# A 31-tap convolution shared out between TensorE, VectorE and GpSimd

**Profiler page.** How to read it: one execution, slowest core, us unless ns; L and a number is a source line. 1 busy time by engine, 2 the same in 40 slices (tenths; PEclk the granted TensorE clock), 3 DMA queues, 4 the chain that set the end, 5 groups by cost and what they waited for, 6 DMA issues and landing times.

```text
span 1060.2 us, 19711 instructions
## 1 busy us (share of the span) xinstructions
PE 949.7 (90%) x8522; PEld 860.9 (81%) x8522; DVE 537.6 (51%) x619; ACT 452.4 (43%) x588; POOL 57.8 (5%) x34
## 2 busy tenths in 40 slices
PE   3998999988899999995988978999878969999996
PEld 1996887777699999884977868998767769999885
DVE  3341454448467778536445575234554454555543
ACT  4332445443365555434544333133444354344332
POOL 1000000000000000004000110342000000000000
PEclk9995899998989999997999999999989979999999
DMA  8750322243534555553513220222433325554540
GB/s 306 244 168 37 120 80 80 80 142 137 176 117 164 195 167 189 198 190 108 193 68 121 81 82 3 82 81 84 155 106 113 120 100 178 184 193 164 193 158 40
DMA packets 20930, 143.00 MB, mean 135 GB/s; under 512 B 2447, under 2 KB 2491, under 8 KB 4609
## 3 DMA queue, kind: packets, MB, share of 16 engines
q1 hardware_dynamic: 18720, 134.23, 36.5%
q0 software_dynamic: 2000, 6.74, 1.8%
q10 hardware_dynamic: 144, 1.05, 0.3%
HBM read 140.94 MB, written 1.07 MB: 134 GB/s over the span
## 4 chain that ended last, share of the span: by engine, by line
PE 79%; DVE 11%; ACT 7%; issue 2%; DMA 1%; SPq 0%; ACTq 0%; DVEq 0%
PE ps L1366 21%; PE ps L1368 21%; PE ps L1367 21%; PE ps L1664 3%; PE ps L1604 2%; DVE w_lo L814 2%; ACT w_hi L423 2%; PE ps L1477 2%; PE ps L1394 2%; PE ps L1487 1%; ACT sc L508 1%; DMA x<-in_x 1%; PE ps L1508 1%; ACT xn L436 1%; DVE xn L1280 1%
## 5 line engine op out<-in xcount | busy, mean ns | idle before, releaser
L814 DVE TENSOR_TENSOR w_lo<-raw,w_hi 128x2048 fp32r<-128x2048 f32 x118 | 270.2, 2290 | 227.8 <-ACT w_hi L423 227.8
L1366 PE MATMUL ps<-hT_hi,w_hi 128*128 128x256 f32 x1304 | 378.0, 290 | 5.4 <-DVE w_lo L814 5.4
L1367 PE MATMUL ps<-hT_lo,w_hi 128*128 128x256 f32 x1304 | 372.8, 286 | 0.0
L1368 PE MATMUL ps<-hT_hi,w_lo 128*128 128x256 f32 x1304 | 372.5, 286 | 0.0
L423 ACT ACTIVATE w_hi<-raw 128x2048 fp32r<-128x2048 f32 x126 | 240.6, 1910 | 148.1 <-PE ps L1368 147.5
L1366 PEld LDWEIGHTS ps<-hT_hi,w_hi 128*128 128x128 f32 x1304 | 254.7, 195 | 12.3 <-issue 10.7
L1367 PEld LDWEIGHTS ps<-hT_lo,w_hi 128*128 128x128 f32 x1304 | 254.5, 195 | 0.2
L1368 PEld LDWEIGHTS ps<-hT_hi,w_lo 128*128 128x128 f32 x1304 | 254.2, 195 | 0.0
L1366 PE MATMUL ps<-w_hi,hT_hi 128*128 128x256 f32 (+2 forms) x208 | 72.0, 346 | 6.9 <-DVE hT_lo L867 6.9
L1394 PE MATMUL ps<-masks,xn 128*128 128x128 f32 x96 | 22.4, 409 | 57.9 <-DVE xn L851 47.6
L1367 PE MATMUL ps<-w_lo,hT_hi 128*128 128x256 f32 (+2 forms) x208 | 70.6, 339 | 0.0
(11 more groups left out here) (277 smaller groups left out, 1045.6 us busy)
## 6 DMA issues: line engine op xcount, KB each, us to landing
raw<-in_weights SPq DMA_DIRECT2D x126, 1024.0 KB, 4.9
row_gain<-in_rows_vec POOLq DMA_DIRECT2D x4, 512.0 KB, 4.3
bias<-bias_scratch POOLq DMA_DIRECT2D x1, 1536.0 KB, 10.9
masks<-in_masks ACTq DMA_DIRECT2D x1, 1025.5 KB, 7.5
x<-in_x SPq DMA_DIRECT2D x2, 512.0 KB, 7.9
xn<-in_mem POOLq DMA_DIRECT2D x2, 512.0 KB, 4.3
out<-x SPq DMA_DIRECT2D x2, 512.0 KB, 2.6
bias<-bias_scratch POOLq DMA_DIRECT2D x1, 768.0 KB, 7.5
```

The lines of the kernel that those rows point to most:

```text
L814: V.tensor_tensor(w_lo[:, n % SPLIT, :], raw[:, n % RAW, :], w_hi[:, n % SPLIT, :].bitcast(F32), ALU.subtract).then_inc(sems["lo_ready"], 1)
L1366: mm(dst, left[0], right[0], start=first, stop=False)
L1367: mm(dst, left[0], right[1], start=False, stop=False)
L1368: return mm(dst, left[1], right[0], start=False, stop=last)
```

**Starting point.**

| | before |
|---|---|
| median of three runs | 1061.7 us (1059.21 to 1063.88) |
| profiled execution | 1061.98 us, span 1060.2 us |
| busy: TensorE / VectorE / ScalarE / GpSimd | 949.7 / 537.6 / 452.4 / 57.8 us |
| chain that ended last | TensorE 79%, VectorE 11%, ScalarE 7% |
| VectorE's weight splits (128 x 2048), each | 2290 ns, 118 of them |
| GpSimd's weight splits (128 x 2048), each | 4565 ns, 8 of them |

**Reference program.**

```python
def conformer_conv(u, conv_w, conv_b, ln_g, ln_b):      # u: (1, 256, 1024), D_CONV = 512, 31 taps
    h = u[..., :D_CONV] * jax.nn.sigmoid(u[..., D_CONV:])
    h = lax.conv_general_dilated(
        h, conv_w[:, None, :], window_strides=(1,), padding=[(CONV_WIDTH_2 - 1, 0)],
        dimension_numbers=("NWC", "WIO", "NWC"), feature_group_count=D_CONV) + conv_b
    h = layer_norm(h, ln_g, ln_b)
    return jax.nn.silu(h)
...
        p = h @ w_in_first
        y_conv = conformer_conv(p[..., :2 * D_CONV], conv_w[i], conv_b[i], conv_ln_g[i], conv_ln_b[i])
        y_rwkv, v_first = rwkv7_mix(p[..., 2 * D_CONV:], mu, w0[i], w_up[i], ...)
```

**Modification.** TensorE convolves only tiles 0 and 1, once, behind unit 7. Tile 2 is summed on VectorE in two accumulators (even taps in `cacc`, odd taps in `odd_taps`), some pairs of taps behind each of units 2 to 8 by `TAP_PLAN`. Tile 3 is summed on GpSimd, four taps to an instruction of 128 x 1024, each instruction waiting for the one before. The slabs are reordered so that tiles 2 and 3 of `glu` are ready behind unit 2, tiles 0 and 1 behind unit 6. GpSimd builds diagonals for two tiles, not four.

```diff
-IN2 = {"lora": 0, "gate": (1, 5), "value": (2, 6), "k": (3, 4), "r": (7, 8), "v": (9, 10)}
+IN2 = {"lora": 0, "gate": (5, 1), "value": (6, 2), "k": (3, 4), "r": (7, 8), "v": (9, 10)}
...
+            def pool_taps():
+
+                pool.wait_ge(sems["lora_out"], 3)
+                u = FIRST_UNIT["in2"] + IN2["value"][1]
+                pool.wait_ge(out_freed[u % 2], u // 2 + 1)
+                step = Steps(pool, sems["pool_step"])
+                t = 3
+                for tap in range(0, TAPS, 4):
+                    count = min(4, TAPS - tap)
+                    one = glu[:, t, tap:tap + T]
+                    shifted = bass.AP(one.tensor, one.offset, [one.ap[0], [1, count], [1, T]])
+                    col = VEC["tap"] + 4 * tap + t
+                    taps = vec[:, col:col + 4 * count - 3:4].unsqueeze(2).broadcast_to([P, count, T])
+                    dst = tap_prod if tap else tap_sum
+                    if tap:
+                        step.settle()
+                    step.do(nc.gpsimd.tensor_tensor(dst[:, 0:count, :], shifted, taps, ALU.mult))
+                    if tap:
+                        step.settle()
+                        step.do(nc.gpsimd.tensor_tensor(tap_sum[:, 0:count, :], tap_sum[:, 0:count, :], tap_prod[:, 0:count, :],
+                                                        ALU.add))
+                step.settle()
+                step.do(nc.gpsimd.tensor_tensor(tap_prod[:, 0:2, :], tap_sum[:, 0:2, :], tap_sum[:, 2:4, :], ALU.add))
+                step.settle()
+                step.do(nc.gpsimd.tensor_tensor(tap_sum[:, 0, :], tap_prod[:, 0, :], tap_prod[:, 1, :], ALU.add))
+                step.settle()
+                nc.gpsimd.tensor_scalar(cacc[:, t, :], tap_sum[:, 0, :], vec[:, VEC["conv_b"] + t:VEC["conv_b"] + t + 1], None,
+                                        ALU.add).then_inc(sems["conv_pool"], 1)
...
-            for t in range(4):
+            for t in range(PE_TILES):
                 taps = vec[:, VEC["tap"] + t:VEC["tap"] + 4 * TAPS:4]
                 nc.gpsimd.tensor_tensor(tap_diag[t], m("ident32").unsqueeze(1).broadcast_to([P, TAPS, 32]),
...
-            pool.wait_ge(sems["lora_out"], 3)
+            pool_taps()
             load_row_gain(1, 0)
...
+            def conv_taps(pairs):
+
+                t = 2
+                for _ in range(pairs):
+                    first = 2 * tap_pairs[0]
+                    tap_pairs[0] += 1
+                    if first:
+                        settle()
+                    for tap in (first, first + 1):
+                        if tap == TAPS:
+                            settle()
+                            V.tensor_tensor(cacc[:, t, :], cacc[:, t, :], odd_taps, ALU.add).then_inc(sems["conv_dve"], 1)
+                            break
+                        dst = odd_taps if tap % 2 else cacc[:, t, :]
+                        src, col = glu[:, t, tap:tap + T], VEC["tap"] + 4 * tap + t
...
+                            do(V.scalar_tensor_tensor(out=dst, in0=src, scalar=vec[:, col:col + 1], in1=dst, op0=ALU.mult,
+                                                      op1=ALU.add))
+
+            TAP_PLAN = {2: 2, 3: 2, 4: 1, 5: 3, 6: 4, 7: 3, 8: 1}
...
+                if i == IN2["value"][1]:
+                    wait_unit(u0 + i)
+                if i in TAP_PLAN:
+                    conv_taps(TAP_PLAN[i])
...
-                elif i == 4:
-                    pe.wait_ge(sems["logw_ready"], 9)
-                    convolve(0)
-                elif i == 5:
-                    conv_totals(0)
...
                 elif i == 7:
-                    convolve(1)
+                    pe.wait_ge(sems["logw_ready"], 9)
+                    convolve()
...
                 elif i == 9:
-                    pe.wait_ge(sems["cacc_ready"], 4)
+                    pe.wait_ge(sems["cacc_ready"], PE_TILES)
+                    pe.wait_ge(sems["conv_dve"], 1)
+                    pe.wait_ge(sems["conv_pool"], 1)
                     for t in range(4):
                         last = mm(ps[:, 5, 0:T], ones_all, cacc[:, t, :], start=(t == 0), stop=(t == 3))
```

More of the change, by code:

```diff
@@ L96 @@
 LEVELS = 6
+PE_TILES = 2
 TAP_GROUPS = 4
@@ L151 @@
     "base_ready", "silu_ready", "prod_ready", "g_hi_ready", "g_lo_ready",
-    "late_in", "taps_ready", "shift_base", "conv_mm", "conv_evac", "conv_sum", "cacc_ready", "cmean_ready",
+    "late_in", "taps_ready", "shift_base", "conv_mm", "conv_evac", "conv_sum", "conv_dve", "pool_step", "conv_pool", "cacc_ready", "cmean_ready",
     "cmean_used", "csq_ready", "cvar_ready", "crstd_ready", "cn_ready", "csilu_ready",
@@ L310, in build @@
         by_k, by_kr, by_br = stk[:, 0, :, :], stk[:, 1, :, :], rwide("P").rearrange("p (u n) -> p u n", u=16)
-        tap_homes = (tok[:, 0, :, :].rearrange("p a n -> p (a n)"), tok[:, 1, :, :].rearrange("p a n -> p (a n)"),
-                     tok[:, 2, :, :].rearrange("p a n -> p (a n)"), rwide("v"))
+        tap_homes = (tok[:, 0, :, :].rearrange("p a n -> p (a n)"), rwide("v"))
         tap_diag = [home[:, 0:TAPS * 32].rearrange("p (k n) -> p k n", k=TAPS) for home in tap_homes]
         partial = stk[:, :, :, :].rearrange("p a u n -> p (a u n)").rearrange("p (i n) -> p i n", i=4)
+        odd_taps = state[:, 0, :, :].rearrange("p t n -> p (t n)")
+        tap_prod, tap_sum = (tok[:, i, :, :].rearrange("p a n -> p (a n)").rearrange("p (k n) -> p k n", k=4) for i in (1, 2))
         csq = tok[:, 2, :, :].rearrange("p a n -> p (a n)").rearrange("p (t n) -> p t n", t=4)
@@ L593, in mix_base, with conv_out, conv_total @@
                         .then_inc(sems["shift_base"], 1)
[L595 to L599, removed]
+            def conv_out():
+                act.wait_ge(sems["conv_mm"], 1)
                 for i in range(4):
                     A(partial[:, i, :], bank(4 + i), ACT.Copy).then_inc(sems["conv_evac"], 1)
[L603 to L608, removed]
+            def conv_total():
+                act.wait_ge(sems["conv_sum"], 1)
+                for t in range(PE_TILES):
+                    A(cacc[:, t, :], ps[:, 4, t * T:(t + 1) * T], ACT.Identity,
                       bias=vec[:, VEC["conv_b"] + t:VEC["conv_b"] + t + 1]).then_inc(sems["cacc_ready"], 1)
@@ L637, in _ @@
                     A(rwide("g"), banks(6, 2), ACT.Copy).then_inc(sems["logw_ready"], 1)
-                elif i == 4:
-                    conv_out(0)
                 elif i == 5:
@@ L642, in _ @@
                     A(rwide("r"), rwide("kk"), ACT.Square).then_inc(sems["kksq_ready"], 1)
-                    conv_total(0)
                 elif i == 6:
@@ L652, in _ @@
                 elif i == 7:
-                    conv_out(1)
+                    conv_out()
                 elif i == 8:
-                    conv_total(1)
+                    conv_total()
             def to_token_rows(n, i, b):
@@ L1073, in _ @@
             n0, u0 = FIRST_SLAB["in2"], FIRST_UNIT["in2"]
+            tap_pairs = [0]
+            def conv_taps(pairs):
[12 more added lines that the diff above has]
+                        src, col = glu[:, t, tap:tap + T], VEC["tap"] + 4 * tap + t
+                        if tap == 0:
+                            do(V.tensor_scalar(dst, src, vec[:, col:col + 1], vec[:, VEC["conv_b"] + t:VEC["conv_b"] + t + 1],
+                                               ALU.mult, ALU.add))
+                        elif tap == 1:
+                            do(V.tensor_scalar(dst, src, vec[:, col:col + 1], None, ALU.mult))
+                        else:
+                            do(V.scalar_tensor_tensor(out=dst, in0=src, scalar=vec[:, col:col + 1], in1=dst, op0=ALU.mult,
+                                                      op1=ALU.add))
+            TAP_PLAN = {2: 2, 3: 2, 4: 1, 5: 3, 6: 4, 7: 3, 8: 1}
             mixed = [0]
@@ L1587, in to_tokens, with convolve @@
                 last.then_inc(sems["tok_ready"], 1)
-            def convolve(half):
-                pe.wait_ge(sems["taps_ready"], 2 * half + 2)
-                u = FIRST_UNIT["in2"] + IN2["value"][half]
+            def convolve():
+                pe.wait_ge(sems["taps_ready"], PE_TILES)
+                u = FIRST_UNIT["in2"] + IN2["value"][0]
                 pe.wait_ge(out_freed[u % 2], u // 2 + 1)
-                if half == 1:
-                    pe.wait_ge(sems["conv_evac"], 4)
-                for t in (2 * half, 2 * half + 1):
+                for t in range(PE_TILES):
                     for r in range(TAPS_PER_GROUP):
@@ L1603, in convolve @@
                                 rows = slice(32 * i, 32 * i + 32)
-                                last = mm(ps[32 * j:32 * j + 32, 4 + i, t % 2 * T:t % 2 * T + T], tap_diag[t][rows, tap, :],
+                                last = mm(ps[32 * j:32 * j + 32, 4 + i, t * T:t * T + T], tap_diag[t][rows, tap, :],
                                           glu[rows, t, tap:tap + T], start=(r == 0),
@@ L1607, in convolve, with conv_totals @@
```

(21 more changed lines are left out.)

**Forecast.** TensorE sets the end before; after, VectorE and GpSimd taking turns need 35 + 15 + 36 = 86 us in a stretch of 77: plus 9 to plus 20, about 3 us given back before the stage. Forecast 1076 us, 1055 to 1090.

**Effect.** The kernel now needs 0.9% more time.

The change made the kernel slower: 1072.06 us (1068.81 to 1076.83), against 1061.51 us before; the ratio is 1.009, with a 95% interval of 1.0067 to 1.0113. The profiled execution spans 1070.6 us, 10.4 us more than before.

The account below looks back on a forecast made before the run.

Parts of the forecast that it names:

- One half of the convolution goes, so about 15 us leave TensorE: Second block's input projections: dropping two channel tiles, which hold TensorE 14.9 us, frees about 15 us and a pass of sums.
- The taps of tile 2 are about 15 us of VectorE work: Second block's input projections: 30 multiply-adds at 0.42 us, a few short ones and settling add about 15 us on VectorE.
- GpSimd's sums take about 36 us: Second block's input projections: eight products and seven sums of 1024 columns, with three short sums, take GpSimd about 36 us.
- VectorE and GpSimd don't run side by side: A VectorE instruction with operands in SBUF, as weight splits and nearly all taps, waits out the GpSimd one.
- TensorE waits for the low half of the next slab: Next slab's low half sits behind the taps in VectorE's order, so TensorE waits; plus 20 us as the worst likely.
- 86 us in a stretch of 77: VectorE and GpSimd together need about 35 + 15 + 36 us in a stretch that should have shrunk to 62.
- plus 9 us as the least: Perfect packing of VectorE's and GpSimd's work in the projections' stretch of 77 us still gives plus 9 us.
- Two fewer diagonal builds on GpSimd give back 3 us: Before the stage, where VectorE normalises, two fewer diagonal builds on GpSimd give back about 3 us.
- The way to the other side: VectorE's taps run back to back between GpSimd's instructions, seldom held; gains 15 and 3 us, 1044 us; faster: 0.2.

**Why the prediction was right.**

The main cause, shown: while GpSimd sums tile 3, VectorE's instructions wait for GpSimd's, so the weight splits for two projections (units 5 and 6 of the eleven) come late, and TensorE waits 13.75 and 9.6 us for them. With GpSimd's sums alone left out the kernel took 1053.78 us, against 1072.06 us for the whole change; with VectorE's taps alone left out it still took 1069.11 us, and the kernel before 1061.5 to 1062.9 us.

- **One half of the convolution goes, so about 15 us leave TensorE: right as a removal, too much as a gain.** With one half convolved and nothing put in its place the kernel took 1050.17 us, 12.7 us under the kernel before. The convolution had also covered a wait: without it TensorE stands 4.64 us for a split that waits for ScalarE's sigmoids, and then runs unit 5 at a granted clock of 0.70.
- **The taps of tile 2 are about 15 us of VectorE work: right in size.** VectorE was busy 548.0 us with the taps and 535.0 us without, when GpSimd summed nothing. By themselves they cost about 3.6 us of time (1053.78 against 1050.17), little more than the spread of the runs.
- **GpSimd's sums take about 36 us: right.** 38.2 us busy, from 524.2 to 563.8, its own waits for VectorE included.
- **VectorE and GpSimd don't run side by side: right, and the heart of the matter.** While GpSimd summed, a tap took 2.00 to 2.57 us, against 0.48 alone. VectorE's instructions in that stretch took about 21 us more than alone. Taking the sums away gave 18 us. With GpSimd busy for 41.41 us on memsets instead, which write and do not read, the taps took 0.48 us and the kernel 1057.67 us.
- **The Trainium skill bears on this** in the page "SBUF — State Buffer", section "Who interferes with whom": a VectorE instruction with two SBUF inputs contends with a GpSimd instruction that reads SBUF and not with one that only writes it. The runs agree: 2.00 to 2.57 us beside the sums, 0.48 beside the memsets.
- **TensorE waits for the low half of the next slab: right.** It waited 13.75 us before unit 5 and 9.6 us before unit 6.
- **The sum.** From TensorE's end of unit 4 to its end of unit 7 the stage went from 34.7 us (536.7 to 571.4) to 46.5 us (535.65 to 582.1): plus 23.3 for the two waits, less a wait of 0.4 that stood there before; plus 4.7 for units 5 and 6 at a lower clock (together 16.6 us, 11.9 before); minus 14.9 for the half convolution and about 1 for its totals. That is plus 11.8 us, to a tenth; the stage begins 1.05 us sooner, so 10.7 us, and the span grew by 10.4. The forecast was plus 14.
- **That the forecast came so near is in part luck.** It added VectorE's work, the taps and all 36 us of GpSimd's sums to 86 us in a stretch of 77, and so had plus 9 us as the least. But VectorE's instructions grew by 21 us, not 36: VectorE was idle for 6 us of GpSimd's chain, until 530.9, and its instructions with a PSUM operand were not held. With 21 the same reckoning gives 71 us, 6 less than 77 and so a gain, and VectorE did still idle, for 11.35 us, ahead of the split for unit 9. The time was lost in the order of the work, at the two late splits, and not for want of room on the two engines. The forecast set the hold too high and left out TensorE's lower clock (4.7 us) and the wait that the convolution had covered (4.64 us); these errors have opposite signs.
- **Two fewer diagonal builds on GpSimd give back 3 us: too much.** VectorE's normalising before the stage ended 2.0 us sooner (495.41, before 497.39), and 1.05 us of it was left at the end of unit 4. The multiplies that had taken 2.12 and 2.21 us took 0.75 each, but the second then waited 0.60 us for ScalarE's statistics.
- **The way to the other side fell.** It had VectorE's taps pass back to back between GpSimd's instructions, for 1044 us. Of four taps in a row each waited for a GpSimd instruction, the second of a pair (2.57 and 2.56 us) as well as the first (2.11 and 2.00), though nothing in VectorE's program parts the two of a pair.
- **Not in the forecast:** TensorE's lower clock after its waits, 4.7 us of the 11.8.

**What to carry to other kernels.**

Before work is shared out to GpSimd, look at what VectorE does in the same stretch: where both engines read SBUF for two operands, they do not run side by side. Here 38.2 us of GpSimd's sums stretched VectorE's instructions by 21 us, and by 20 us when the taps were taken out and other instructions met the sums. What counts is the step behind them that feeds TensorE: the taps ahead of the splits cost about 3.6 us by themselves, the held instructions ahead of the splits over 18, although every engine but TensorE looks at most 53% busy on the page. And a piece taken off TensorE is worth less than its duration when it covered a wait of another engine.

**What the runs showed of the hardware.**

- The hold goes by whole instructions and both ways: a tap of 0.48 us took up to 2.57 us behind a GpSimd sum, and a GpSimd sum took 4.29 us (its like 2.40) behind VectorE's split.
- VectorE and GpSimd took turns one instruction each. A chain of 18 dependent GpSimd instructions stretched VectorE by 21 us with the taps in its way, and by 20 us without them, when later instructions (products, scans, a split) moved up and took the turns instead.
- VectorE's multiplies by a column in SBUF are held by writes too: four took 3.46 us beside GpSimd's memsets and 1.14 alone, while four scans (2.42, 2.43 alone) and the taps (0.48 each) were not touched.
- TensorE's granted clock has two levels, 1.2 and 2.4 GHz; a mean between them is a stretch that had both. After 13.75 us of idling TensorE ran unit 5 at a mean granted clock of 0.65 in 8.6 us; after 4.64 us of idling, in the run without GpSimd's sums, at 0.71 in 8.1 us. The short wait cost nearly as much clock as the long one.
